# Norms at the layer boundaries: x transposed unscaled, its root brought in as a row; the last two pieces of a sum by quarters; mixers begun on half of the tokens

## The diff under test

At each boundary the order of the work and three operations change. The last two pieces of a sum, not only the last one, are multiplied quarter by quarter: a quarter gets both its products before the next quarter starts. x is transposed as it is, each quarter as soon as it has been added up, so the transposes no longer wait for the root. The root of a token tile is brought across the partitions by one product of its broadcast column with the identity (a row in every partition), and VectorE multiplies the transposed x first by the gain and then by this row, two passes where there was one. A mixer's first two weight products are begun for the first token tile alone, ahead of the transposes of the second tile; an FFN's first product takes all of its products with the high part of x first, and those with the low part after them. At the boundary between the blocks x is no longer normed, written back and normed again: x times the gain is formed at once, both sums of squares are taken side by side, and the scaled x is written back later. The rounding of the first weight piece of the next part stands ahead of the quarters, that of the second piece behind them.

```diff
...
-def norm_steps(m):
-    return ([("sq", m, i) for i in range(3)] + [("rs", m, 0), ("sq", m, 3), ("rs", m, 1)]
-            + [("norm", m, 0, 0), ("norm", m, 0, 1), ("norm", m, 1, 0), ("nl", m, 0, 0), ("norm", m, 1, 1),
-               ("nl", m, 1, 0), ("nl", m, 0, 1), ("nl", m, 1, 1)])
-def woven(quarters, then):
-    return ([s for i in range(3) for s in (quarters[i], then[i])] + [then[3], quarters[3]] + then[4:])
+def boundary(last, m, pieces, half_steps=(), scaled=False):
+    first, second = pieces
+    def q(i, a):
+        return last + (i, a)
+    def xe(i):
+        return [("xe", i)] if scaled else []
+    out = [("sh", first), ("sl", first), q(0, 0), q(0, 1)] + xe(0) + [("sq", m, 0), q(1, 0), q(1, 1)] + xe(1)
+    out += [("xt", m, 0, 0), ("sq", m, 1), ("rs", m, 0), q(2, 0), ("xt", m, 0, 1), q(2, 1)] + xe(2)
+    out += [("sq", m, 2), ("rn", m, 0), ("xm", m, 0, 0), ("xm", m, 0, 1), q(3, 0)]
+    if half_steps:
+        out += [("nl", m, 0, 0), ("nl", m, 0, 1), ("sh", second), q(3, 1), ("sq", m, 3), half_steps[0], ("xt", m, 1, 0),
+                ("rs", m, 1), ("sl", second), ("xt", m, 1, 1), ("rn", m, 1), half_steps[1],
+                ("xm", m, 1, 0), ("xm", m, 1, 1), ("nl", m, 1, 0), ("nl", m, 1, 1)]
+    else:
+        out += [("xt", m, 1, 0), q(3, 1)] + xe(3) + [("sq", m, 3), ("sh", second), ("nl", m, 0, 0), ("rs", m, 1),
+                ("xt", m, 1, 1), ("nl", m, 0, 1), ("rn", m, 1), ("xm", m, 1, 0), ("xm", m, 1, 1), ("nl", m, 1, 0),
+                ("nl", m, 1, 1), ("sl", second)]
+    return out + [("xu", i) for i in range(4) if scaled]
+BOUNDARY = {"sh", "sl", "wl", "dl", "sq", "xt", "rs", "rn", "xm", "nl", "dh"}
+def quarters(last):
+    return [last + (i, a) for i in range(4) for a in range(2)]
...
-LAST_BRANCH = [("br", 2, 0), ("br", 2, 1), ("ms", 0), ("br", 2, 2), ("ms", 1), ("wo", 0), ("br", 2, 3), ("ms", 2),
-               ("wo", 1), ("ms", 3), ("wo", 2)]
-WO_LAST = [("wl", i) for i in range(4)]
...
+LAST_BRANCH = [("br", 2, 0), ("br", 2, 1), ("ms", 0), ("br", 2, 2), ("ms", 1), ("br", 2, 3), ("wo", 0), ("ms", 2),
+               ("ms", 3), ("wo", 1)]
...
+LEADS1 = [("in", 0), ("in", 1)], [("dh", 0), ("dh", 1)]
...
+LEADS2 = [("in", o) for o in DENSE_ORDER[:2]], [("dh", o) for o in DENSE_ORDER[:2]]
+def ffn_leads(f):
+    return [("gu", f, 0), ("gu", f, 1)]
+BEFORE2 = ([s for s in boundary(("dl", 1), 0, ffn_leads(0)) if s[0] != "dl"] + ffn_steps(0)
+           + boundary(("dl", 0), 1, *LEADS2))
...
+AFTER2 = LAST_BRANCH + boundary(("wl",), 2, ffn_leads(1)) + ffn_steps(1) + quarters(("dl", 1))
...
+        steps = boundary(last, 0, *((ffn_leads(0),) if L[0] else LEADS1), scaled=L == (1, 0))
+        out += [(LAYERS[n - 1], s) if s[0] in ("wl", "dl") else (L, s) for s in steps if n or s[0] != "wl"]
+        start = PLANS[L[0]].entry + 1
+        out += [(L, s) for s in order[start:len(order) - 8]]
+        last = ("dl", 1) if L[0] else ("wl",)
+    return out + [(L, s) for s in END]
+def at_end():
+    q = quarters(("dl", 1))
+    return (q[0:2] + [("sq", "end", 0)] + q[2:4] + [("sq", "end", 1)] + q[4:6] + [("rs", "end", 0), ("sq", "end", 2), ("xn", 0)]
+            + q[6:7] + [("xn", 1)] + q[7:8] + [("sq", "end", 3), ("rs", "end", 1), ("xn", 2), ("xn", 3)])
+END = at_end()
...
+        xe = v(scratch[:, DM:DM + TT * DM], t=TT, n=DM)
+        xe_squares = v(scratch[:, 3 * DM:3 * DM + TT * DM], t=TT, n=DM)
...
+            def load_gain(last):
+                sp.wait_ge(*drained(last, ("br", 2, 3)))
+                gain = a["final_norm_2" if last[0] else "final_norm_g"]
+                sp.dma_start(final_gain, gain.partition_broadcast(P)).then_inc(end_gain.sem, 16)
             def head(L, before):
                 for n, piece in enumerate(PLANS[L[0]].pieces[:RING]):
+                    if n == 2 and L == (1, 0):
...
-            def norm(L, m, t, half_):
-                acc = claim(L, ("norm", m, t, half_))
-                if half_ == 0:
-                    pe.wait_ge(*diag_done(L, 2 * m + t + 1))
+            def x_turned(L, m, t, h):
+                acc = claim(L, ("xt", m, t, h))
+                src = xv
+                if (L, m) == ((0, 0), 0):
+                    pe.wait_ge(*x_ready(L, m, 2 * t + h))
+                elif (L, m) == ((1, 0), 0):
+                    src = xe
+                    pe.wait_ge(xe_done.sem, 2 * t + h + 1)
                 for i in range(4):
-                    k = 4 * half_ + i
-                    mm = pe.matmul(acc[:, i * P:(i + 1) * P], xv[:, t, k * P:(k + 1) * P], diag[:, t],
-                                   start=True, stop=True)
-                mm.then_inc(fills(L, ("norm", m, t, half_)), 1)
-            def h_ready(L, m, t=1):
-                return {0: x_low(L, 4 * m + 1 + t), 4: x_low(L, 4 * m + 3 + t)}
+                    k = 4 * h + i
+                    mm = turn(acc[:, i * P:(i + 1) * P], src[:, t, k * P:(k + 1) * P])
+                mm.then_inc(fills(L, ("xt", m, t, h)), 1)
+            def root_row(L, m, t):
+                acc = claim(L, ("rn", m, t))
+                pe.wait_ge(*rstd_done(L, 2 * m + t + 1))
+                pe.matmul(acc[:, 0:P], x_rstd[:, t:t + 1].to_broadcast([P, P]), ident, start=True, stop=True)\
+                  .then_inc(fills(L, ("rn", m, t)), 1)
+            def h_ready(L, m, t):
+                return {0: x_low(L, 4 * m + 2 * t + 1), 4: x_low(L, 4 * m + 2 * t + 2)}
+            def first_product(acc, lhs, L, m):
+                for h in range(2):
+                    pe.wait_ge(*x_high(L, 4 * m + 3 + h))
+                    for k in range(4 * h, 4 * h + 4):
+                        pe.matmul(acc, lhs(k)[0], h_high[:, k], start=(k == 0), stop=False)
+                        pe.matmul(acc, lhs(k)[1], h_high[:, k], start=False, stop=False)
+                for h in range(2):
+                    pe.wait_ge(*x_low(L, 4 * m + 3 + h))
+                    for k in range(4 * h, 4 * h + 4):
+                        pe.matmul(acc, lhs(k)[0], h_low[:, k], start=False, stop=(k == KD - 1))
+                return mm
...
-            def wo_last(L, i):
+            def wo_last(L, i, a):
                 if i == 0:
-                    arrived(L, ("wo", 3))
-                    pe.wait_ge(*m_low(L, 4))
-                wo_quarter(L, 3, i, (0, 1)).then_inc(fills(L, ("wo", 0), i), 1)
+                    arrived(L, ("wo", 2 + a))
+                    pe.wait_ge(*m_low(L, 3 + a))
+                mm = wo_quarter(L, 2 + a, i, (0, 1))
+                if a:
+                    mm.then_inc(fills(L, ("wo", 0), i), 1)
+                elif i == 3:
+                    mm.then_inc(wo_used.sem, 1)
...
+                    to = acc[:, s * SEQ:(s + 1) * SEQ]
+                    if j == s == 0:
+                        first_product(to, lambda k: both(w, k, part), L, 2 * f)
+                    else:
+                        mm = dense_product(to, lambda k: both(w, k, part), lambda k: both(h_parts, k))
...
-            def down_last(L, f, i):
+            def down_last(L, f, i, a):
+                dd = DOWNS - 2 + a
                 if i == 0:
-                    arrived(L, ("down", f, DOWNS - 1))
-                    pe.wait_ge(*hid_lo_done(L, f * FT + FT))
-                down_quarter(L, f, DOWNS - 1, i, (0, 1)).then_inc(fills(L, ("dn", f, 0), i), 1)
+                    arrived(L, ("down", f, dd))
+                    pe.wait_ge(*hid_lo_done(L, f * FT + 2 * dd + 2))
+                mm = down_quarter(L, f, dd, i, (0, 1))
+                if a:
+                    mm.then_inc(fills(L, ("dn", f, 0), i), 1)
+                elif i == 3:
+                    mm.then_inc(hid_used.sem, 1)
...
+                ins = act.activation(squares[:, t, cols], xv[:, t, cols], ACT.Square, scale=DM ** -0.5,
+                                     accum_out=x_ss[:, i:i + 1])
+                if (L, m) == ((1, 0), 0):
+                    act.wait_ge(xe_done.sem, i + 1)
+                    ins = act.activation(xe_squares[:, t, cols], xe[:, t, cols], ACT.Square, scale=DM ** -0.5,
+                                         accum_out=xe_ss[:, i:i + 1])
+                ins.then_inc((end_ss if m == "end" else ss_done).sem, 1)
+            def norm_high(L, m, t, h):
+                act.wait_ge(*(drained(L, ("rn", m, t)) if h else x_normed(L, 2 * m + t + 1)))
                 part = 4 * h, 4 * h + 4, t * P, (t + 1) * P
                 copy(quarter_of(h_high, *part), quarter_of(hT, *part)).then_inc(x_high.sem, 1)
+            def x_times_root(L, i):
+                t, cols = i // 2, slice(512 * (i % 2), 512 * (i % 2) + 512)
+                act.wait_ge(xe_rstd_done.sem, t + 1)
+                act.activation(xv[:, t, cols], xe[:, t, cols], ACT.Copy, scale=xe_rstd[:, t:t + 1])\
+                   .then_inc(x_scaled.sem, 1)
...
+                ins = dve.tensor_scalar(x_var[:, one], x_ss[:, 2 * t:2 * t + 1], x_ss[:, 2 * t + 1:2 * t + 2], EPS,
+                                        ALU.add, ALU.add)
```

(64 more changed lines are left out.)

87 lines of the change are left out of this document (44 added, 43 removed).

## The program it belongs to

```python
def rms_norm(x, g=None):
    xf = x.astype(jnp.float32)
    y = xf * lax.rsqrt(jnp.mean(xf * xf, axis=-1, keepdims=True) + EPS)
    return y if g is None else y * g.astype(jnp.float32)
...
# first block, each of 2 layers: h = rms_norm(x, norm_g); proj = h @ w_in (1024 x 8704); three branches
    return x + (merged @ w_out).astype(x.dtype)
# and at its end:
    return rms_norm(x, final_norm_g).astype(x.dtype)
...
# second block, each of 2 layers (D_FF = 2816, w_in 1024 x 7096):
        x = x + 0.5 * swiglu(rmsnorm(x, ffn1_norm[l]), ffn1_w_gu[l], ffn1_w_down[l])
        x = x + hybrid_mixer(rmsnorm(x, mix_norm[l]), cos, sin, w_in[l], ...)
        x = x + 0.5 * swiglu(rmsnorm(x, ffn2_norm[l]), ffn2_w_gu[l], ffn2_w_down[l])
    return rmsnorm(x, final_norm)
```

## Baseline

| what | value |
|---|---|
| time, median of 3 runs | 2144.22 us (2142.36 to 2145.10) |
| the profiled execution, its own time | 2144.97 us |
| its span in the profile | 2143.2 us |
| TensorE busy (matmuls) | 2047.4 us, 96% of the span |
| VectorE busy | 1164.6 us, 54% |
| ScalarE busy | 868.3 us, 41% |
| GpSimd busy | 199.2 us, 9% |
| TensorE's share of the chain that ended last | 92% |
| mean granted clock of TensorE | 0.987 |

### Its profile

One profiled execution on the slowest core, in us unless ns is written; L12 is line 12 of the kernel. 1 busy time (PEld: TensorE's weight loads), 2 busy tenths in 40 slices (PEclk: granted clock), 3 DMA queues, 4 the chain that ended last, 5 costly groups with the idle time before them and its releaser, 6 DMA issues.

```text
span 2143.2 us, 38529 instructions
## 1 busy us (share of the span) xinstructions
PE 2047.4 (96%) x16796; PEld 1906.9 (89%) x16796; DVE 1164.6 (54%) x1507; ACT 868.3 (41%) x1260; POOL 199.2 (9%) x234
## 2 busy tenths in 40 slices
PE   5999999999979999999999999999999999999998
PEld 4999989899969998899988899899988899888997
DVE  4476345574355556854535555565558545355554
ACT  3444224443134345654332444444356443324443
POOL 0300013000100001310111000000013111110000
PEclk9999999999999999999999999999999999999999
DMA  5455444454446655433324465555654333335563
GB/s 178 153 170 165 155 159 158 138 171 146 156 128 183 191 180 157 141 100 104 111 84 134 143 193 180 170 184 180 194 158 143 100 100 100 100 118 152 183 190 135
DMA packets 347582, 320.54 MB, mean 150 GB/s; under 512 B 9899, under 2 KB 317592, under 8 KB 347416
## 3 DMA queue, kind: packets, MB, share of 16 engines
q1 hardware_dynamic: 345640, 317.60, 46.8%
q10 hardware_dynamic: 1776, 0.48, 0.1%
HBM read 317.01 MB, written 1.05 MB: 148 GB/s over the span
## 4 chain that ended last, share of the span: by engine, by line
PE 92%; DVE 3%; ACT 2%; DMA 1%; issue 1%; POOL 0%; ACTq 0%; SPq 0%; DVEq 0%; POOLq 0%
PE banks L1054 24%; PE banks L1055 24%; PE banks L1056 23%; PE banks L1049 9%; PE banks L1470 3%; PE banks L1075 2%; PE banks L1084 1%; DVE ring_low L1888 1%; ACT ring_high L1598 1%; PE banks L1206 1%; PE banks L1193 1%; DVE hT_low L1888 1%; DMA pos_i<-in_positions 0%; DVE hT L1888 0%; DMA ring<-in_w_out 0%
## 5 line engine op out<-in xcount | busy, mean ns | idle before, releaser
L1888 DVE TENSOR_TENSOR ring_low<-ring,ring_high 128x2048 fp32r<-128x2048 f32 x272 | 627.5, 2308 | 406.7 <-ACT ring_high L1598 405.0
L1054 PE MATMUL banks<-h_high,ring_high 128*128 128x256 f32 x2752 | 791.1, 287 | 7.0 <-DVE hT_low L1888 7.0
L1055 PE MATMUL banks<-hT_low,ring_high 128*128 128x256 f32 x2752 | 780.1, 283 | 0.0
L1056 PE MATMUL banks<-h_high,ring_low 128*128 128x256 f32 x2752 | 779.9, 283 | 0.0
L1598 ACT ACTIVATE ring_high<-ring 128x2048 fp32r<-128x2048 f32 x272 | 518.8, 1908 | 227.3 <-PE banks L1056 130.3
L1054 PEld LDWEIGHTS banks<-h_high,ring_high 128*128 128x128 f32 x2752 | 529.4, 192 | 14.2 <-issue 10.3
L1055 PEld LDWEIGHTS banks<-hT_low,ring_high 128*128 128x128 f32 x2752 | 529.6, 192 | 1.8 <-issue 0.5
L1056 PEld LDWEIGHTS banks<-h_high,ring_low 128*128 128x128 f32 x2752 | 529.2, 192 | 0.0
L1598 ACT ACTIVATE scratch<-banks 128x256 f32<-128x256 f32 (+3 forms) x302 | 130.4, 449 | 341.5 <-PE banks L1075 126.2
L1054 PE MATMUL banks<-ring_high,h_high 128*128 128x256 f32 (+1 forms) x768 | 237.9, 310 | 5.3 <-DVE hT_low L1888 3.7
L1055 PE MATMUL banks<-ring_low,h_high 128*128 128x256 f32 (+1 forms) x768 | 232.7, 303 | 0.0
(11 more groups left out here) (178 smaller groups left out, 1813.9 us busy)
## 6 DMA issues: line engine op xcount, KB each, us to landing
ring<-in_w_in SPq DMA_DIRECT2D x122, 1024.0 KB, 5.0
ring<-in_ffn_w_gu SPq DMA_DIRECT2D x176, 512.0 KB, 4.8
ring<-in_ffn_w_down SPq DMA_DIRECT2D x44, 1024.0 KB, 4.8
ring<-in_w_out SPq DMA_DIRECT2D x16, 1024.0 KB, 4.8
ring<-in_w_branch SPq DMA_DIRECT2D x12, 1024.0 KB, 4.9
ring<-in_w_br_mla SPq DMA_DIRECT2D x4, 1024.0 KB, 4.9
ring<-in_w_br_fox SPq DMA_DIRECT2D x4, 1024.0 KB, 5.0
ring<-in_w_br_dn SPq DMA_DIRECT2D x4, 1024.0 KB, 4.9
```

Of the source, the lines that this page charges most:

```text
L1054: pe.matmul(acc, lhs[0], rhs[0], start=start, stop=False)
L1055: pe.matmul(acc, lhs[0], rhs[1], start=False, stop=False)
L1056: return pe.matmul(acc, lhs[1], rhs[0], start=False, stop=stop)
L1888: return dve.tensor_tensor(o, i0, i1, op)
```

## A guess before measuring

The prediction took TensorE to bound the kernel, waiting for the norm where the change acts. Its terms, 8 + 2 + 4 + 4 + 2 - 2.5 = 17.5 us, led from 2144.2 to about 2127 us, range 2117 to 2138 us.

## Measured

The kernel after takes 2141.54 us (median of 20 runs, 2130.99 to 2142.64), the kernel before 2144.52 us (median of 20). The medians are 3.0 us apart (0.14%), where 17.5 us were forecast. So the kernel is faster by 3 to 5 us. The profiled execution after took 2141.97 us, its span is 2140.2 us.

The account below looks back on a forecast made before the run.

Parts of the forecast that it names:

- The gain in idle time: Whole kernel: 16 us less TensorE idle time, 8 of it between the blocks and 4 at the start.
- The third term: All norms: 16 added products for the rows of roots, at 0.17 us each, cost about 2.5 us.
- Between the blocks: Boundary between the blocks: 8 of 13.6 us idle time go, as one norm of two leaves the chain; clock gives 2 us.
- Two FFN boundaries: Ahead of two FFNs, alike in the two layers: 1 us of idle time and 1 us of clock each, 4 us.
- The start: Start of the kernel, where x is there early: 4 us of 7.0 us idle time go.
- Two mixer boundaries: Ahead of two mixers: 1 us gained each, 2 us.
- The other two boundaries wait little: The two boundaries not counted in the sum: they wait little, so no gain was forecast there.
- The clock: Gives back 2 us between the blocks and 1 us ahead of each of two FFNs, 4 us.
- The rival: Each boundary: late rounding and VectorE's extra passes, 22 us in all, make TensorE wait for weights; 2150 us; slower had chance 0.04.

## Review

### Why the forecast of 2127 us was wrong

The forecast was 17.5 us faster: 16 us of idle time and 4 us of clock gained, less 2.5 us for added products. The direction was right, the size was not: the kernel went from 2144.5 to 2141.5 us. Two steps failed. The gain in idle time was some 4 us and not 16 us, because the forecast priced the chain behind the last quarter by its parts, with a root of 0.56 us, and had no term for the place of that chain in VectorE's queue. And the clock took 12 to 14 us where it was to give back 4 us. The third term had the wrong sign as well: TensorE's own work fell by 12 us where 2.5 us more were forecast, and this alone kept the kernel from becoming slower.

**The main cause is the order of VectorE's work at the four boundaries ahead of mixers, and the half clock that follows.** The variance and root of the second token tile stand behind a gain that waits for transposes, and these stand behind the first half product. The root then runs beside VectorE's subtraction for the next weight piece and takes 2.53 us instead of 0.55 us. TensorE stood still for 3.17 us in one stretch at each of these boundaries, and the granted clock then read 0.5 for some us. With VectorE's subtraction and the variance moved ahead of that gain, and nothing else changed, the kernel took 2119.5 us, 22 us less, and 1.2% below the kernel before (ratio 0.9882, interval 0.9867 to 0.9896). Each of the four stages with such a boundary gained 4.9 to 6.5 us by that. Of the 22 us, 10.6 us are idle time of TensorE; its time at work under the half clock fell from 73.7 to 45.5 us, worth 12 to 14 us. The clock's part is the less certain one. With ScalarE's order at the FFN boundaries changed first (2132.1 us), the same change of VectorE's order brought 13.3 us (to 2118.8 us), of which 11.7 us were idle time, and the work at the half clock fell only from 51.7 to 48.5 us.

**Which half of it costs.** With the root still beside the subtraction (2.53 us) but both early, the kernel took 2119.0 us. With the subtraction moved behind the tile's second gain, so that the root was free of it (0.55 us) but both stayed late, it took 2136.9 us. So the late place costs most, and the collision costs only where nothing covers it. The Trainium skill, "SBUF — State Buffer", section "SBUF: two separate sides", says that VectorE and GpSimd share a pair of ports which one instruction holds for its whole length, and names VectorE operations with two SBUF inputs against GpSimd operations that read SBUF. The traces agree: four roots of 2.53 us, each beside a subtraction of 2.28 us with two SBUF inputs, and the other roots of one column at 0.55 us, or 1.0 us in one case between the blocks.

**The sum of the parts.** Against the kernel before, three things changed.
- TensorE's work fell. The forecast took the norm's 32 instructions of before as going on and added 16 products, for 2.5 us more. In fact, a block that took two instructions takes one as a transpose: 16 instructions took 2.02 us at the full clock before (the row below), and the same eight blocks 1.03 us after. All of the norms' instructions on TensorE took 40.1 us before; after, the transposes took 19.5 us and the rows of roots 8.6 us. That is 12 us less.
- Idle time fell by 3.8 us (95.8 to 92.0 us of the span; 73.7 to 69.3 us without the ends and the shortest stretches), not by 16 us.
- The time at half clock rose by 31.9 us (58.2 to 90.1), and the part of it in which TensorE was at work by 27.6 us (46.1 to 73.7). At half speed that costs 14 us; by the spacing of its products, 0.21 us against 0.12 us, it costs 12 us.

In the chain of waits of the kernel before (start, us, what), the transposing products of the boundary at 323 us stand as:

```profile
323.44 2.02 PE banks L1084 x16
```

Counting TensorE's busy time under the half clock as half, the spans split without a rest: -13.0 us of work, -3.8 us of idle time and +13.8 us of clock make -3.0 us. The work ahead of the clock's first record (6.5 us before, 8.3 us after) would shift 1 us at most between work and clock. For the kernel with VectorE's new order it is -10.8 - 14.4 - 0.3 = -25.5 us.

**Term by term.**
- Between the blocks, 8 us of idle time and 2 us of clock were forecast. The stage gained 6.8 us, and idle time in the window fell by 6.3 us: right in kind, somewhat too large. The clock's 2 us failed. The forecast took the mean clock of 0.80 for a loss of 5 us, but of the 10.2 us at half clock there before, TensorE was at work for only 3.3 us, so at most 1.6 us could come back. After, the mean rose to 0.87, and TensorE was at work at the half clock for 5.5 us.
- Two FFN boundaries, 4 us: 2.5 and 3.1 us, 5.6 us in sum. Near in size, and in part by luck: half of the 4 us was to come from the clock, which was to rise at 1186 us and fell from 0.93 to 0.87 instead. The idle time of that window fell by 0.8 us, near the 1 us forecast. The smaller work on TensorE, not forecast, made up for the clock.
- The start, forecast 4 us faster: it was 5.5 us slower. The forecast saw that x is there early, and not that the transposes are then no longer what is waited for. TensorE idled 7.42 us for the first root, 2.26 us more for the first half product's inputs and 3.17 us for the second root. Before, its norm products kept it at work from 26.5 us on, with 0.5 us of idle time up to 42 us, and from 34 us it ran 33 to 36 products in 4 us, at the full clock. After, the window from 38 to 42 us had a clock of 0.53 and 12 products, as these windows show (start:end, us, busy us and instructions of the engines, clock, DMA share, GB/s):

```profile
34.00:38.00 4.00, 2.24 (x16) 2.00 (x15) 2.16 (x3) 0.00 (x0) 1.26 (x1) 1.00 0.01 2
38.00:42.00 4.00, 2.59 (x12) 2.62 (x13) 3.14 (x5) 1.06 (x2) 1.27 (x1) 0.53 0.00 0
42.00:46.00 4.00, 4.00 (x24) 4.00 (x24) 2.90 (x3) 1.96 (x2) 0.00 (x0) 0.61 0.02 4
```

With VectorE's new order the start was at +0.3 us.
- Two mixer boundaries (823 and 1577 us), forecast 2 us faster: 0.0 us (-0.2 and +0.2). This is the step that the main cause explains: the forecast had the variance and a root of 0.56 us follow the squares at once. The longest idle stretch grew there from 2.37 to 3.16 us, and at 320 us from 0.84 and 0.58 us in two pieces to 3.17 us in one.
- "The other two boundaries wait little" and were left out: the one at 1383 us lost 3.6 us, as ScalarE waited 2.06 us for a weight piece to land and rounded it ahead of the high parts of x. With these two exchanged it lost 0.9 us.
- The clock, forecast to give back 4 us: it took 12 to 14 us. This step failed by sign. The forecast let the clock rise wherever idle time fell. In each of the five stretches of 3.15 to 3.17 us in the trace after, the half clock begins before TensorE is back at work. In the run with VectorE's new order none of the four short ones left at the mixers (0.35 to 0.77 us) is followed by it. The length of one stretch doesn't decide it alone: in the trace after, half clock also begins right behind stretches of 1.46 us (at 1016 and 1771 us) and of 1.71 us (at 221 us). With the stretch at the mixers cut into 1.19 and 1.6 us, it followed at three of the four.
- The rival, late rounding that makes TensorE wait for weights after the boundary (2150 us), didn't come about: from 1200 to 1250 us, right behind the boundary at 1186 us, TensorE is busy for all 50 us in both traces, and none of its idle stretches of over 0.25 us in the trace after ended, by the profile, with the rounding or the subtraction of a weight piece.

**Single runs differ along with the clock.** Of the 20 runs of the kernel after, 11 had a mean granted clock of 0.979 to 0.980 and took 2141.1 to 2142.6 us, eight had 0.983 to 0.984 and took 2134.5 to 2139.5 us, and one had 0.988 and took 2131.0 us. The kernel before had 0.986 to 0.991. So the one run at the clock of the kernel before took 2131.0 us, near the forecast, and the median run, below that clock, 2141.5 us. The runs with VectorE's new order had 0.986 to 0.987 and 2118.2 to 2120.7 us.

**Is it the transposes?** The Trainium skill, "TensorE: Matmul & The Clock Gate", section "Part 4: PE-mode transpose", says that a transpose by the transpose operation doesn't count as work for the clock in the way products do. With all of them done as plain products the half clock fell from 90.1 to 76.8 us, or to 66.6 us without the first 34.3 us, where the kernel after has no clock record. The idle stretches were shorter too (2.71 us at the mixers), and the kernel took 2145.0 us, as it had some 15 us more work on TensorE. With all transposes kept and VectorE's order changed, the half clock was 56.0 us. So the transposes are not what cost the 22 us; whether they have a part in the rest is neither shown nor excluded. Also open is why the same idle stretch of 3.17 us is followed by the half clock in one run and not in another: at the start it was so in the kernel after, and it wasn't in the run that changed only ScalarE's order at the FFN boundaries. That run, with all four long stretches at the mixers in place, had 59.5 us of half clock.

### What to carry to other kernels

When work is moved ahead on one in-order engine, walk through the other engines' queues as well: a short step that others wait for (here a variance of 0.20 us) must not stand behind a step that waits for work filled in elsewhere. Put long passes where their engine was idle, and count instructions, not blocks. When you forecast what a shorter chain is worth, price the clock by the time in which TensorE is at work at the half clock, not by the mean clock of a window, and don't count on it to rise because idle time falls: here 4 us less of idle time went with 28 us more of work at the half clock. Give the clock a range of its own, since runs of one kernel differed by 11 us with it.

### What the runs showed of the hardware

- A root of one column on GpSimd took 0.55 us alone and 2.53 us beside a VectorE subtraction of 2.28 us with two inputs in SBUF. It took 0.55 us beside VectorE's gain, whose one large input is in PSUM.
- A float32 transpose of a 128x128 block took one TensorE instruction, eight in 1.03 us; the plain product with the identity took two, sixteen in 1.95 us.
- The granted clock fell to 1.2 GHz in each of five idle stretches of 3.15 to 3.17 us in one trace. Removing 10 us of such stretches took 34 us of half clock away, and 22 us were gained where the idle time alone was 10.6 us; in another pair of runs the same removal took away 0.4 us of half clock, and 13.3 us were gained. Half clock also began behind stretches of 1.46 and 1.71 us.
- The clock's records begin at 20.6 us of the trace with plain products and at 32 to 36 us of the others. Ahead of them the profile reads 1.00, while products start every 0.21 us, the spacing of the half clock (0.12 us at the full one).
